# Cross attention in one long transformer kernel: where three waits of TensorE are filled

### Which function is being tuned?

```python
def memory_cross_attention(h, m, w_q, w_kv, w_o):
    q = to_heads(h @ w_q, XATTN_HEADS)
    kv = m @ w_kv
    k, v = jnp.split(kv, 2, axis=-1)
    k = to_heads(k, XATTN_HEADS)
    v = to_heads(v, XATTN_HEADS)
    s = jnp.einsum('bhsd,bhmd->bhsm', q.astype(jnp.float32), k.astype(jnp.float32))
    p = jax.nn.softmax(s * (XATTN_HEAD_DIM ** -0.5), axis=-1)
    o = jnp.einsum('bhsm,bhmd->bhsd', p, v.astype(jnp.float32)).astype(h.dtype)
    ...
    return o @ w_o

x = x + memory_cross_attention(rms_norm(x, xattn_norm[l]), rms_norm(mem, mem_norm[l]),
                               xattn_w_q[l], xattn_w_kv[l], xattn_w_o[l])
```

### Which lines change?

Four things move; nothing is computed otherwise.

- The spread of the norm's factors is issued after 3 of the 8 tiles of the second projection (q1) instead of after it, and VectorE then reads q0 before it sums the squares of the memory instead of after.
- Scores of the last head (3) go to banks 0 and 1, and no longer wait for the exponentials of head 2.
- Output rows 0 and 1 are begun with tiles 0 and 1 (head 0) ahead of the values of head 2; row 2 with tiles 0 to 3 behind those values, and row 3 with the same tiles behind the turn of the last probabilities. The eight rows now lie in eight banks.
- ScalarE copies a head's turned probabilities before the next head's exponentials, and splits the weights of output row 3 ahead of the values of head 1.

```diff
--- before.py
+++ after.py
@@ -217,6 +217,12 @@
             pe.matmul(out, w_hi, lo[:, k0 + j, :], start=False, stop=False)
             mm = pe.matmul(out, w_lo, hi[:, k0 + j, :], start=False, stop=last and j == order[-1])
         return mm.then_inc(self.units_done, 1) if done else mm
+
+    def products_around(self, out, u, hi, lo, at, between):
+
+        self.products(out, u, u, hi, lo, order=range(at), last=False, done=False)
+        between()
+        return self.products(out, u, u, hi, lo, order=range(at, UNIT_TILES), first=False)
 
     def token_products(self, outs, u, hi, lo, k_tiles, width, first, last):
 
@@ -635,18 +641,22 @@
 
         c = self.c
         c.products(c.bank(self.banks[m]), self.u0 + m, self.u0 + m, self.hi, self.lo, order=tiles, last=False,
-                   wait_tile=self.wait_tile if m == 0 else None, done=False)
-
-    def tensor(self, pe, parts=0, early=()):
+                   wait_tile=self.wait_tile, done=False)
+
+    def tensor(self, pe, early={}):
+
         c = self.c
         for m in range(DT):
             before = [n for n in range(m) if self.banks[n] == self.banks[m]]
             if before:
                 pe.wait_ge(c.x_updated, self.next.done(before[-1]))
-            order = [k for k in self.order if m >= parts or k not in early]
+            order = [k for k in self.order if k not in early.get(m, ())]
 
             c.products(c.bank(self.banks[m]), self.u0 + m, self.u0 + m, self.hi, self.lo, order=order,
-                       first=m >= parts, wait_tile=self.wait_tile if m == 0 else None)
+                       first=m not in early, wait_tile=self.wait_tile if m == 0 else None)
+        if 0 in self.banks:
+
+            pe.wait_ge(c.x_updated, self.next.done(self.banks.index(0)))
 
     def scalar(self, act, split_first=True):
         c = self.c
@@ -1165,6 +1175,8 @@
     TURNS = [f"q{t}" for t in range(4)] + [f"k{t}" for t in range(DT)] + [f"q{t}" for t in range(4, DT)]
     SCALE = 256 ** -0.5
 
+    EARLY = {0: [0, 1], 1: [0, 1], 2: [0, 1, 2, 3], 3: [0, 1, 2, 3]}
+
     def __init__(self, chip, norm, following):
         c = self.c = chip
         self.norm, self.u0 = norm, FIRST_UNIT["xattn"]
@@ -1196,7 +1208,13 @@
         self.steps = Tally(c, "xattn_vector_steps")
         self.turns = Turns(c, "xattn", self.TURNS)
         self.out = Out(c, self.u0 + len(self.UNITS), following, self.mixed_hi, self.mixed_lo,
-                       list(range(DT)), {k: (self.mixed_lo_ready, k + 1) for k in range(DT)})
+                       list(range(DT)), {k: (self.mixed_lo_ready, k + 1) for k in range(DT)},
+                       banks=(2, 3, 1, 0, 4, 5, 6, 7))
+
+    @staticmethod
+    def score_bank(h):
+
+        return 0 if h == 3 else 2
 
     def loads(self, queue, mem):
 
@@ -1215,11 +1233,11 @@
         def scores(h):
 
             turns.wait_read(pe, f"q{2 * h + 1}")
-            if h >= 1:
+            if 1 <= h < 3:
                 pe.wait_ge(self.exp_done, TB * h)
             for b in range(TB):
                 for j in range(2):
-                    mm = pe.matmul(c.psum[:, 2 + b // 2, (b % 2) * M:(b % 2 + 1) * M],
+                    mm = pe.matmul(c.psum[:, self.score_bank(h) + b // 2, (b % 2) * M:(b % 2 + 1) * M],
                                    self.q[:, h % 2, j, b * P:(b + 1) * P], self.k[:, 2 * h + j, :],
                                    start=j == 0, stop=j == 1)
             mm.then_inc(self.scores_done, 1)
@@ -1250,8 +1268,7 @@
 
         project("q0", c.x_hi, c.x_lo)
         norm.tensor_stat()
-        project("q1", c.x_hi, c.x_lo)
-        norm.tensor_spread()
+        c.products_around(turns.take(pe, "q1"), self.unit("q1"), c.x_hi, c.x_lo, 3, norm.tensor_spread)
         for t in range(2, 4):
             project(f"q{t}", c.x_hi, c.x_lo)
         pe.wait_ge(self.mem_summed, 1)
@@ -1285,10 +1302,16 @@
         scores(3)
         values(1)
         turn_p(2)
+        pe.wait_ge(self.exp_done, 3 * TB)
+        for m in range(2):
+            self.out.tensor_part(m, self.EARLY[m])
         values(2)
+        pe.wait_ge(self.exp_done, 4 * TB)
+        self.out.tensor_part(2, self.EARLY[2])
         turn_p(3)
+        self.out.tensor_part(3, self.EARLY[3])
         values(3)
-        self.out.tensor(pe)
+        self.out.tensor(pe, self.EARLY)
 
     def scalar(self, act):
         c, norm = self.c, self.norm
@@ -1301,7 +1324,7 @@
             if h >= 1:
                 act.wait_ge(self.p_turned_done, h)
             for b in range(TB):
-                act.activation(self.p[:, b, :], c.psum[:, 2 + b // 2, (b % 2) * M:(b % 2 + 1) * M], ACT.Exp,
+                act.activation(self.p[:, b, :], c.psum[:, self.score_bank(h) + b // 2, (b % 2) * M:(b % 2 + 1) * M], ACT.Exp,
                                bias=self.bias[:, b:b + 1], scale=self.SCALE, accum_out=self.sums[:, b:b + 1]
                                ).then_inc(self.exp_done, 1)
 
@@ -1336,20 +1359,21 @@
         exps(0)
         ahead("q4")
         ahead("q5")
+        copy_turned(0)
         exps(1)
-        copy_turned(0)
         ahead("q6")
         upper(0)
         ahead("q7")
+        copy_turned(1)
         exps(2)
-        copy_turned(1)
+        c.split_ahead(self.out.u0, self.out.u0)
         upper(1)
+        copy_turned(2)
         exps(3)
-        copy_turned(2)
         upper(2)
         copy_turned(3)
         upper(3)
-        self.out.scalar(act)
+        self.out.scalar(act, split_first=False)
 
     def vector(self, dve):
         c, norm, turns, chain = self.c, self.norm, self.turns, self.steps
@@ -1367,7 +1391,8 @@
             dve.wait_ge(self.scores_done, h + 1)
             if h >= 1:
                 dve.wait_ge(self.exp_done, TB * h)
-            chain.own(dve, dve.tensor_reduce(self.most[:], c.psum[:, 2:4, :].rearrange("p c (b m) -> p (c b) m", m=M),
+            banks = slice(self.score_bank(h), self.score_bank(h) + 2)
+            chain.own(dve, dve.tensor_reduce(self.most[:], c.psum[:, banks, :].rearrange("p c (b m) -> p (c b) m", m=M),
                                              AX.X, ALU.max))
             own(dve, dve.tensor_scalar(self.bias[:], self.most[:], -self.SCALE, None, ALU.mult),
                 self.max_ready, h + 1)
@@ -1393,10 +1418,10 @@
                                            ALU.subtract), self.mixed_lo_ready, i + 1)
 
         norm.vector_rstd()
+        query(0)
         dve.wait_ge(self.mem_squared, 1)
         own(dve, dve.tensor_reduce(self.mem_sum[:], self.mem_squares[:].rearrange("p t m -> p m t"), AX.X, ALU.add),
             self.mem_summed, 1)
-        query(0)
         for t in range(DT):
             dve.wait_ge(self.mem_hi_ready, t + 1)
             own(dve, dve.scalar_tensor_tensor(self.mem_lo[:, t, :], self.mem[:, t, :], c.column("mem_norm", t),
```

### What did one profiled run look like?

How to read it: one execution, slowest core, us unless ns; L and a number is a source line. 1 busy time by engine, 2 the same in 40 slices (tenths; PEclk the granted TensorE clock), 3 DMA queues, 4 the chain that set the end, 5 groups by cost and what they waited for, 6 DMA issues and landing times.

```text
span 2318.8 us, 29339 instructions
## 1 busy us (share of the span) xinstructions
PE 2230.3 (96%) x10442; PEld 1831.1 (79%) x10442; DVE 955.6 (41%) x1453; ACT 843.5 (36%) x1245; POOL 900.0 (39%) x379
## 2 busy tenths in 40 slices
PE   8999999999999999999989889999999989999999
PEld 6888886788786788888867668888887768888887
DVE  5222222453524522222235755555322885555500
ACT  5332323423423332333324534444322553444421
POOL 3444443322462344444432124444443104444453
PEclk9999999999999999999999879999999879999999
DMA  5333333212342233233331022323333102323332
GB/s 177 94 94 101 104 100 98 73 55 64 100 144 66 73 96 100 94 94 106 109 112 54 29 63 85 97 90 102 107 109 118 37 19 91 91 91 104 95 110 81
DMA packets 58686, 210.26 MB, mean 91 GB/s; under 512 B 6640, under 2 KB 7408, under 8 KB 58224
## 3 DMA queue, kind: packets, MB, share of 16 engines
q1 hardware_dynamic: 56736, 202.07, 28.9%
q10 hardware_dynamic: 1872, 7.10, 0.8%
HBM read 207.05 MB, written 2.10 MB: 90 GB/s over the span
## 4 chain that ended last, share of the span: by engine, by line
PE 74%; issue 13%; DVE 6%; POOL 6%; ACT 1%; DMA 0%; POOLq 0%; DVEq 0%; ACTq 0%
PE psum L216 22%; PE psum L217 22%; PE psum L218 22%; POOL w_lo L181 6%; PE psum L234 1%; PE psum L235 1%; PE psum L236 1%; DVE swa_s L2166 1%; PE psum L1247 1%; PE psum L1222 1%; DVE swa_most L2172 1%; PE psum L806 1%; DVE swa_s L2184 1%; PE psum L2004 0%; PE psum L802 0%
## 5 line engine op out<-in xcount | busy, mean ns | idle before, releaser
L181 POOL TENSOR_TENSOR w_lo<-w_raw,w_hi 128x1024 fp32r<-128x1024 f32 x375 | 899.8, 2406 | 1399.9 <-ACT w_hi L170 1399.7
L216 PE MATMUL psum<-x_hi,w_hi 128*128 128x512 f32 x1808 | 717.6, 397 | 20.8 <-DVE w_lo L188 9.6
L217 PE MATMUL psum<-x_lo,w_hi 128*128 128x512 f32 x1808 | 712.0, 394 | 0.0
L218 PE MATMUL psum<-x_hi,w_lo 128*128 128x512 f32 x1808 | 711.2, 393 | 0.0
L170 ACT ACTIVATE w_hi<-w_raw 128x1024 fp32r<-128x1024 f32 x379 | 394.1, 1053 | 610.5 <-PE psum L218 572.5
L216 PEld LDWEIGHTS psum<-x_hi,w_hi 128*128 128x128 f32 x1808 | 344.3, 190 | 96.7 <-DVE w_lo L188 9.6
L218 PEld LDWEIGHTS psum<-x_hi,w_lo 128*128 128x128 f32 x1808 | 343.7, 190 | 73.6
L217 PEld LDWEIGHTS psum<-x_lo,w_hi 128*128 128x128 f32 x1808 | 344.0, 190 | 72.1 <-issue 0.2
L256 DVE SCALAR_TENSOR_TENSOR x<-psum,x 128x512 f32<-128x512 f32 x64 | 44.3, 692 | 389.7 <-PE psum L218 389.7
L217 PE MATMUL psum<-ffn_hidden_lo,w_hi 128*128 128x512 f32 x352 | 137.0, 389 | 0.0
L218 PE MATMUL psum<-ffn_hidden_hi,w_lo 128*128 128x512 f32 x352 | 137.0, 389 | 0.0
(11 more groups left out here) (311 smaller groups left out, 2614.3 us busy)
## 6 DMA issues: line engine op xcount, KB each, us to landing
w_raw<-in_stream SPq DMA_DIRECT2D x379, 512.0 KB, 3.6
swa_bias<-in_swa_bias ACTq DMA_DIRECT2D x1, 2048.0 KB, 9.5
out<-x SPq DMA_DIRECT2D x8, 256.0 KB, 4.6
ab_bias<-in_ab_bias ACTq DMA_DIRECT2D x1, 1792.0 KB, 7.0
x<-in_x_in SPq DMA_DIRECT2D x4, 256.0 KB, 7.1
x<-in_x_in ACTq DMA_DIRECT2D x4, 256.0 KB, 7.0
xattn_mem<-in_mem ACTq DMA_DIRECT2D x1, 1024.0 KB, 4.8
mix_k_turned<-in_gate_w ACTq DMA_DIRECT2D x1, 256.0 KB, 3.6
```

The lines of the kernel that those rows point to most:

```text
L181: pool.tensor_tensor(self.w_lo[:, split, :], self.w_raw[:, raw, :], self.w_hi[:, split, :].bitcast(F32), ALU.subtract).then_inc(self.w_lo_ ...
L216: pe.matmul(out, w_hi, hi[:, k0 + j, :], start=first and j == order[0], stop=False)
L217: pe.matmul(out, w_hi, lo[:, k0 + j, :], start=False, stop=False)
L218: mm = pe.matmul(out, w_lo, hi[:, k0 + j, :], start=False, stop=last and j == order[-1])
```

### How fast was the old version?

| what | value |
|---|---|
| median of three runs | 2314.94 us |
| profiled execution: time / span | 2320.56 us / 2318.8 us |
| TensorE busy in the span | 96% |
| TensorE busy from 626 to 646 us | 14.73 us of 20.00, granted clock 0.84 |
| TensorE busy from 733 to 763 us | 23.30 us of 30.00, granted clock 0.94 |
| third projection, first 12 matmuls / those from 646.6 us on, one after the other (chain of waits) | 0.43 us / 0.23 us |
| spread of the norm's factors: start | 635.05 us |

### What was predicted before the run?

The prediction took TensorE, busy for 96% of the span, as the bound. Saving 6.1 us in the first four projections and 7.8 us between the heads, 13.9 us off 2314.9, gave 2301.0 us, range 2297.5 to 2306.0.

### Faster or slower?

About level: a run takes 0.42% less time than it did.

The changed kernel takes 2306.59 us, the median of 11 runs (2303.47 to 2313.21); the kernel before, run beside it, 2317.88 us. The ratio is 0.9958 with a 95% interval of 0.9944 to 0.9973, so 9.7 us faster (6.3 to 13.0); the two medians by themselves differ by 11.3 us. Its profiled execution took 2306.59 us, with a span of 2304.8 us.

What follows compares the result with a forecast made beforehand.

Steps and rivals of the forecast that it cites:

- Faster by over 0.3%: Outcome for the whole kernel: more than 0.3% faster than the kernel before, given a chance of 0.90.
- the wait ahead of the fourth projection: First projections of cross attention: TensorE waits 1.6 us for VectorE's read of q1, replacing a 5.3 us wait.
- the 6.1 us: First four projections: 5.3 less 1.6 us of waiting saved, plus 2.4 us from the clock, together 6.1 us.
- the read of q0 would be in time: Ahead of the third projection: VectorE has read q0 at about 634 us, before q1 ends at about 635.5.
- The clock: Twelve matmuls behind the old wait: a short wait leaves the clock up, 0.23 us apart instead of 0.43, giving 2.4 us.
- The part between the heads: Attention heads of cross attention: moved matmuls fill TensorE's other three waits and the clock stays up, together 7.8 us saved.
- All copies, exponentials and maxima: Between the attention heads: each copy, exponential and maximum is ready before TensorE arrives, so none makes it wait.
- four more switches between kinds of matmul: Between the attention heads: four added switches cost TensorE about 0.3 us each, counted against the saving there.
- The way to a slower kernel: Fourth projection and 36 moved matmuls at low clock, 12 us, plus a copy 2.6 us late: 2315.6 us; slower: chance 0.02.

### Why was the prediction right between the heads and wrong ahead of the fourth projection?

The measured outcome: 9.7 us faster (ratio 0.9958, 0.9944 to 0.9973). Its main cause is that TensorE no longer idles between the attention heads, where it had waited 6.7 us and then worked at a lower clock. From the scores of head 2 to the end of the output projection it took 63.63 us instead of 72.70, and a kernel with only what concerns the heads and the output rows took 63.61 us there and 2305.57 us in all, ratio 0.9944 (0.9925 to 0.9963). The other part, the spread of the norm's factors inside the second projection with q0 read first, brought nothing: alone it measured 2316.19 us against 2314.87, ratio 0.9999 (0.9981 to 1.0018). In the changed kernel one wait of 5.9 us is left, ahead of the fourth projection, because VectorE's eight lower parts of the memory were held up by GpSimd.

- **Faster by over 0.3%** was right for the measured 0.42%, though its interval begins at 0.27%. The time, 2301.0 us with a range up to 2306.0, was too low for the 2306.59 measured, and the 13.9 us forecast became 9.7.
- **The step that failed** is the one that sized the wait ahead of the fourth projection at 1.6 us, and with it the 6.1 us that the earlier spread and the early read of q0 were to save. It took the eight lower parts of the memory, which VectorE forms before it reads q1, at 4.13 us, their time in the trace before. In their new place they took 8.46 us, because GpSimd worked at the same time: those that met a running GpSimd instruction took up to 2.50 us instead of 0.49. So the wait became 5.9 us, and the stretch of four projections went from 25.77 to 25.43 us, 0.3 us less in place of 6.1; with the earlier spread and read alone it grew by 1.0 us. With one of their two SBUF inputs read from PSUM instead, each of the eight took 0.48 us while GpSimd ran over the first six, the wait was 1.5 us and the stretch 19.60 us: 6.2 us less than before, the forecast's term. The Trainium skill, page "SBUF — State Buffer", section "Who interferes with whom", has it that "A DVE instruction with two SBUF inputs contends with a GpSimd instruction that reads SBUF", and that whichever starts later waits for the other. The traces agree: each long one began while a GpSimd instruction ran and ended 0.28 us behind it.
- **Why the wait was there at all**: VectorE works in order, and its read of q1, for which the fourth projection waits, stood behind those eight. That the read of q0 would be in time (634 us forecast, 633.73 to 634.42 in the trace) was right. With q1 also read ahead of the eight, TensorE had no wait in the stretch, which took 17.76 us, and the kernel 2299.64 us, though two of the eight were still 2.5 us long.
- **The clock**: in the kernel before, twelve matmuls behind the wait ahead of the third projection came 0.43 us apart instead of 0.23. The forecast let the low clock go with that wait, for 2.4 us. The wait stayed and so did the low clock: the granted clock of the stretch is 0.87 before and after. In the kernels where the wait was 1.5 us or none, it was 1.00, so this step failed only through the size of the wait.
- **The part between the heads** was right in mechanism and too small: 7.8 us forecast, 9.1 measured. All copies, exponentials and maxima were ready before TensorE came, as forecast: no wait of TensorE is left there, and the values of head 2 fell from 5.40 to 3.59 us at full clock. The 1.2 us set aside for four more switches between kinds of matmul is the term that was mis-sized. No run shows such a cost: eight matmuls of the values and one of the output row behind them took 3.66 us, which is 3.43 and 0.23. Which of the moves in this part (the banks of head 3's scores, the output rows begun early, ScalarE's order) brought how much was not tested.
- **The two misses** have opposite signs, so the total came closer than its larger part by luck: 5.8 us too much ahead of the fourth projection and 1.3 too little between the heads leave 4.5, and 13.9 less 4.5 is the 9.4 us by which cross attention shortened in the trace. The profiled execution as a whole is 14.0 us shorter, but 4.6 us of that lie in stages that the change doesn't touch; the timed 9.7 us agree with the 9.4.
- **The way to a slower kernel** that the forecast named, a low clock through the fourth projection and the 36 moved matmuls and a late copy, came about in one piece alone: some matmuls of the fourth projection ran at the low clock behind the 5.9 us wait. Between the heads the granted clock was 1.00, and no copy came late.

### What carries over to other kernels?

When a change moves an instruction in time, its duration in the old trace holds only for what ran beside it there: for VectorE instructions with two SBUF inputs, look at what GpSimd does at the new time, and price each meeting at up to GpSimd's whole instruction (here 2.4 to 2.6 us). When a wait is shortened, follow the engine's queue to the next thing that TensorE needs; a wait of 5.3 us here only changed its place, until the read of q1 too was put ahead of the lower parts, which TensorE needs only later. Latencies between attention heads can be filled by matmuls whose inputs are long finished, such as the first tiles of the output projection: 36 of them went there, and TensorE had no wait left.

### What did the runs show of the hardware?

A VectorE instruction with two SBUF inputs that met a running GpSimd instruction was held until that one's end, not slowed by a share. The profile of the kernel before had a sign of it: the group of the lower parts of x, the same form at 128x512 (busy, mean ns of one), beside one of them that met no GpSimd instruction, in the timeline of the kernel before.

```profile
L274 DVE SCALAR_TENSOR_TENSOR x_lo<-x,columns,x_hi 128x512 fp32r<-128x512 f32 x56 | 107.6, 1926 | 52.2 <-ACT x_hi L300 52.2
```

```profile
625.05 0.75 DVE L274 SCALAR_TENSOR_TENSOR x_lo<-x,columns,x_hi 128x512 fp32r<-128x512 f32 x1 [0.86 <-ACT x_hi L300]
```

A mean of 1.93 us where one alone takes 0.75 us says that most of them met something. The trace has all 56: the 42 that began while a GpSimd instruction ran took 2.30 to 2.66 us and ended 0.55 us behind it, and the 14 others took 0.74 to 0.75 us. GpSimd lost much less: its two instructions that began during one of the eight took 2.57 and 2.56 us in the changed kernel, against 2.40 and 2.39 with one input in PSUM; one such instruction took 2.42 us in the kernel that read q1 first.

It also happened to an instruction that reads one tile of SBUF. The four scalings of head 2's probabilities took 1.52 us before; in the changed kernel, where the weights of an output row are split at that time, one of the four took 2.43 us instead of 0.35:

```profile
740.66 3.59 DVE L1404 TENSOR_SCALAR xattn_p<-xattn_p,xattn_most 128x256 f32<-128x256 f32 x4
```

```profile
741.37 2.35 POOL L181 TENSOR_TENSOR w_lo<-w_raw,w_hi 128x1024 fp32r<-128x1024 f32 x1 [9.37 <-ACT w_hi L170]
```

In the kernel before, three scalings of heads 0 and 1 that ran beside GpSimd took 2.37 to 2.55 us. TensorE had other work at head 2's, so the hold cost nothing there. The Trainium skill, page "SBUF — State Buffer", section "Who interferes with whom", counts tensor_scalar among the operations that can enter a two-port mode and then take the pair of ports that GpSimd shares. The trace agrees in that it was held, but no run here tells the mode apart. So one tile of SBUF instead of two keeps the eight lower parts free of the hold, and not every instruction.

One thing stays open: the sum over the memory took 3.92 to 3.94 us in all kernels with the earlier spread and q0 read first, and 3.65 to 3.66 in both without. It has one input, and GpSimd ran beside it in all of them. No run separates this 0.3 us.
